# The last two weight units of each output projection taken together, chunk by chunk

## What was changed

In each output projection the units up to the last two are taken as before, one unit after the other. The last two (the last one alone in the mixers of the second block) are taken together: for each output chunk the tile of the second-last and then that of the last unit. The sums and the wait for the first chunk's follower keep their places between the chunks. Both units are marked as done after the last chunk.

```diff
--- before.py
+++ after.py
@@ -487,7 +487,7 @@
                 N, b, nk = c["N"], c["unit"], c["nk"]
                 hi, lo = (h_hi, h_lo) if kind in ("attn", "mix") else (u_hi, u_lo)
 
-                def one(j, i, k, start, stop):
+                def one(j, i, k, start):
                     u, s, _ = unit(b + j, i)
                     pe.wait_ge(S("lo_ready"), u + 1)
 
@@ -495,21 +495,32 @@
                     for d in range(DC):
                         if start and d == 4:
                             pe.wait_ge(S("gated"), c["hid"])
-                        mm = tile(pe, s, d, ps[:, out_bank(d), 0:N], hi[:, k, 0:N], lo[:, k, 0:N], start, stop)
-                        if stop:
-                            mm.then_inc(S("unit_done" if d == DC - 1 else "y_done"), 1)
-                            if d == 2 and follower[0] == "post":
-
-                                pe.wait_ge(S("gy_ready"), DC * follower[1]["post"] + 1)
-                            elif d == 2 and follower[0] == "pre2":
-                                pe.wait_ge(S("x_ready"), follower[1]["x"] + 1)
-                            if d >= 2 and follower[0] != "add":
-                                stat(follower[1], N, d - 2)
-                    if stop and follower[0] != "add":
+                        mm = tile(pe, s, d, ps[:, out_bank(d), 0:N], hi[:, k, 0:N], lo[:, k, 0:N], start, False)
+                    mm.then_inc(S("unit_done"), 1)
+
+                held = 1 if kind == "mix" else 2
+
+                def last_units():
+                    pe.wait_ge(S("lo_ready"), b + nk)
+                    pe.wait_ge(S("ulo_ready"), c["hid"] + 2)
+                    for d in range(DC):
+                        for k in range(nk - held, nk):
+                            mm = tile(pe, (b + k) % RING, d, ps[:, out_bank(d), 0:N], hi[:, k, 0:N], lo[:, k, 0:N],
+                                      False, k == nk - 1)
+                            if d == DC - 1:
+                                mm.then_inc(S("unit_done"), 1)
+                        if d < DC - 1:
+                            mm.then_inc(S("y_done"), 1)
+                        if d == 2 and follower[0] == "post":
+
+                            pe.wait_ge(S("gy_ready"), DC * follower[1]["post"] + 1)
+                        elif d == 2 and follower[0] == "pre2":
+                            pe.wait_ge(S("x_ready"), follower[1]["x"] + 1)
+                        if d >= 2 and follower[0] != "add":
+                            stat(follower[1], N, d - 2)
+                    if follower[0] != "add":
                         stat(follower[1], N, DC - 2)
                         stat(follower[1], N, DC - 1)
-                    if not stop:
-                        mm.then_inc(S("unit_done"), 1)
 
                 if kind == "gu_mod":
                     mod_transpose(pe, 1 if c["mod"] == MB else 3)
@@ -520,16 +531,17 @@
                 if kind not in ("gu", "gu_mod"):
                     pe.wait_ge(S("gated"), c["hid"])
                 for k in range(2):
-                    one(k, 0, k, k == 0, False)
+                    one(k, 0, k, k == 0)
                 if nk == FC:
                     with pe.Fori(0, (nk - 4) // 4) as i:
                         for j in range(4):
-                            one(2 + j, i, 4 * i + (2 + j), False, False)
+                            one(2 + j, i, 4 * i + (2 + j), False)
                     first = 2 + (nk - 4) // 4 * 4
                 else:
                     first = 2
-                for k in range(first, nk):
-                    one(k, 0, k, False, k == nk - 1)
+                for k in range(first, nk - held):
+                    one(k, 0, k, False)
+                last_units()
 
             def conv_pe(c):
                 N, b = c["N"], c["unit"]
```

## The program it belongs to

```python
def swiglu(h, w_gu, w_down):
    gu = h @ w_gu
    return (jax.nn.silu(gu[..., :D_FF]) * gu[..., D_FF:]) @ w_down

def adaln_out(x, y, g, gate, weight):
    return x + weight * gate * rmsnorm(y, g)

def ffn_sublayer(x, mod, k, g_pre, g_post, w_gu, w_down):
    h = adaln_in(x, g_pre, mod[k], mod[k + 1])
    return adaln_out(x, swiglu(h, w_gu, w_down), g_post, mod[k + 2], HALF_STEP)
...
def hybrid_layer(x, ...):
    x = x + 0.5 * swiglu_2(rmsnorm_2(x, ffn1_norm), ffn1_gate, ffn1_up, ffn1_down)
...
    y = jnp.concatenate([y_a, y_b.astype(x.dtype), y_c.astype(x.dtype), y_d], axis=-1) @ w_out
    x = x + y
    x = x + 0.5 * swiglu_2(rmsnorm_2(x, ffn2_norm), ffn2_gate, ffn2_up, ffn2_down)
    return x
```

## Baseline

| | |
|---|---|
| time, median of 3 runs | 3366.32 us (3365.25 to 3374.38) |
| span of the profiled execution | 3363.6 us |
| TensorE busy | 3036.8 us (90%) |
| VectorE busy | 1713.1 us (51%) |
| ScalarE busy | 1539.4 us (46%) |
| chain that ended last | TensorE 79%, VectorE 8%, ScalarE 5%, DMA 3% |
| the three matmuls of a tile (L336, L337, L338) on that chain | 23% each |
| weight loads | 794 of 512 KB, median 3.3 us to landing |

### One profiled run, no edit

One profiled execution on the slowest core, in us unless ns is written; L12 is line 12 of the kernel. 1 busy time (PEld: TensorE's weight loads), 2 busy tenths in 40 slices (PEclk: granted clock), 3 DMA queues, 4 the chain that ended last, 5 costly groups with the idle time before them and its releaser, 6 DMA issues.

```text
span 3363.6 us, 48549 instructions
## 1 busy us (share of the span) xinstructions
PE 3036.8 (90%) x17500; PEld 2494.5 (74%) x17500; DVE 1713.1 (51%) x2207; ACT 1539.4 (46%) x1990; POOL 607.3 (18%) x590
## 2 busy tenths in 40 slices
PE   5999997987999997999878799899859999996799
PEld 1677684665777775888653699899739999984799
DVE  4544325455444325222357554665775656577664
ACT  4544313333444224332245464655636556473463
POOL 0111101011111002220000120221612303061130
PEclk7999998998999998999989899999869999996899
DMA  6344421441444321222220255455305555540255
GB/s 240 129 162 161 134 94 63 155 134 50 160 161 161 113 90 53 94 96 97 75 88 1 69 184 189 139 186 186 107 1 166 184 165 185 171 164 26 94 187 169
DMA packets 118184, 427.44 MB, mean 127 GB/s; under 512 B 13266, under 2 KB 15554, under 8 KB 117586
## 3 DMA queue, kind: packets, MB, share of 16 engines
q1 hardware_dynamic: 115376, 417.38, 37.6%
q10 hardware_dynamic: 2722, 8.89, 0.7%
HBM read 424.09 MB, written 2.13 MB: 127 GB/s over the span
## 4 chain that ended last, share of the span: by engine, by line
PE 79%; DVE 8%; ACT 5%; DMA 3%; issue 3%; POOL 1%; ACTq 0%; SPq 0%; DVEq 0%; POOLq 0%
PE ps L336 23%; PE ps L337 23%; PE ps L338 23%; PE ps L348 3%; PE ps L464 3%; DMA raw<-wst 3%; ACT w_hi L322 1%; DVE w_lo L330 1%; PE ps L592 1%; DVE rstd L1193 1%; ACT hf L890 1%; PE ps L571 1%; DVE gy L1293 1%; ACT sq L863 1%; DVE xT L1296 1%
## 5 line engine op out<-in xcount | busy, mean ns | idle before, releaser
L330 DVE TENSOR_TENSOR w_lo<-raw,w_hi 128x1024 fp32r<-128x1024 f32 x794 | 995.2, 1256 | 1287.9 <-ACT w_hi L322 1286.2
L322 ACT ACTIVATE w_hi<-raw 128x1024 fp32r<-128x1024 f32 x794 | 836.8, 1056 | 955.9 <-DMA raw<-wst 933.4
L336 PE MATMUL ps<-h_hi,w_hi 128*128 128x256 f32 (+1 forms) x3696 | 1202.0, 325 | 75.0 <-DVE h_lo L1208 46.0
L337 PE MATMUL ps<-h_lo,w_hi 128*128 128x256 f32 (+1 forms) x3696 | 1191.3, 322 | 0.0
L338 PE MATMUL ps<-h_hi,w_lo 128*128 128x256 f32 (+1 forms) x3696 | 1190.7, 322 | 0.0
L336 PEld LDWEIGHTS ps<-h_hi,w_hi 128*128 128x128 f32 x3696 | 702.5, 190 | 170.1 <-issue 58.7
L337 PEld LDWEIGHTS ps<-h_lo,w_hi 128*128 128x128 f32 x3696 | 703.2, 190 | 57.5 <-issue 0.5
L338 PEld LDWEIGHTS ps<-h_hi,w_lo 128*128 128x128 f32 x3696 | 703.7, 190 | 55.7
L336 PE MATMUL ps<-u_hi,w_hi 128*128 (+2 forms) x1472 | 496.8, 337 | 5.2 <-DVE MOD L385 5.2
L337 PE MATMUL ps<-u_lo,w_hi 128*128 (+2 forms) x1472 | 480.7, 327 | 0.0
L338 PE MATMUL ps<-u_hi,w_lo 128*128 (+2 forms) x1472 | 480.6, 326 | 0.0
(11 more groups left out here) (264 smaller groups left out, 2092.2 us busy)
## 6 DMA issues: line engine op xcount, KB each, us to landing
raw<-wst SPq DMA_DIRECT2D x794, 512.0 KB, 3.3
mtab<-mixtabs ACTq DMA_DIRECT2D x2, 1280.0 KB, 7.1
xT<-xin ACTq DMA_DIRECT2D x1, 2048.0 KB, 13.5
atab<-attabs ACTq DMA_DIRECT2D x1, 1024.0 KB, 4.8
out<-xT SPq DMA_DIRECT2D x1, 1024.0 KB, 4.8
tabs<-ctabs ACTq DMA_DIRECT2D x1, 880.0 KB, 8.2
skew<-sqb ACTq DMA_DIRECT2D x1, 768.0 KB, 3.5
mod_rows<-modb ACTq DMA_DIRECT2D x36, 8.0 KB
```

The source lines that it names most:

```text
L322: act.activation(w_hi[:, s, :], raw[:, s, :], ACT.Copy).then_inc(S("hi_ready"), 1)
L330: dve.tensor_tensor(w_lo[:, s, :], raw[:, s, :], w_hi[:, s, :], ALU.subtract).then_inc(S("lo_ready"), 1)
L336: pe.matmul(psum, wh, hi, start=start, stop=False)
L337: pe.matmul(psum, wh, lo, start=False, stop=False)
```

## Measured

Change in run time: +0.98%.

| | before | after |
|---|---|---|
| time, median of 4 runs | 3370.31 us | 3401.92 us (3396.82 to 3406.18) |
| after to before | | 1.0098, 95% interval 1.0079 to 1.0118 |
| span of the profiled execution | 3363.6 us | 3404.4 us |
| TensorE busy | 3036.8 us | 3060.0 us |
| mean granted TensorE clock | 0.937 | 0.929 |

The granted clock is the share of TensorE's full speed that the chip granted; 1.00 is its upper level of 2.4 GHz, 0.50 its lower one of 1.2 GHz.

The account below looks back on a forecast made before the run. The prediction took the serial path to the norm, behind a gate that does not move, as the bound: 14 + 9 = 23 us for moved tiles, 4 us for slower matmuls, 2 us for late weights, giving 3395 us (3380 to 3412, 8 in 10).

Parts of the forecast that it names:

- the gate opens at a fixed moment: Before the norm: the first chunk's follower starts only after the weights two units ahead are split, at the same moment as before.
- five tiles move behind the gate: Output projections: five tiles join the serial path to the norm, 3.5 us per wide stage, 1.8 us per narrow, 23 us.
- the longer wait slows the matmuls behind it: Sums behind TensorE's wait before the norm: longer waits slow these matmuls, estimated at 4 us in all.
- the next stage's weights come late: End of each projection: the last two weight slots come free together, delaying the next stage's weights, 2 us in all.
- The rival: Before the norm: followers bound the end, wider spacing hides them, nine waits of up to 2 us go; 3350 us; faster 0.05.

## Looking back

### Why the prediction was right, and which terms were off

The main cause: before the norm TensorE has to wait, after the third output chunk, for the first chunk's follower (the first work that ScalarE and VectorE do on that chunk). With the change this follower starts only when ScalarE and VectorE have split the weights two units ahead; that moment is called the gate here. The change hardly moves the gate, but it leaves only six tiles between the release of the ring slot that these weights are loaded into and the wait, where there were eleven. So five tiles per stage run behind the gate, on the path to the norm, which cost 23 us in nine stages, and the longer wait lets TensorE's clock fall, which cost some 12 us more. The kernel took 1.0098 times as long (1.0079 to 1.0118; 3370.31 to 3401.92 us, 31.6 us more). The prediction was 29 us more, 3395 us, between 3380 and 3412 us. With the change kept and the wait alone moved behind the sixth chunk the kernel took 3368.14 us, 0.9985 of before (0.9969 to 1.0); with the change kept and only that split moved behind the norm it took 3351.82 us, 3.7 us more than the order of before with the same split, 3348.13 us. These runs show the cause from both sides.

Point by point:

- That the gate opens at a fixed moment: right in narrow stages, where the first sum came 2.16 us after the start of the last split before and 2.15 us after. In a wide stage it came somewhat sooner (3.28 and 2.93 us in the first, 3.30 and 2.06 us in the second). There ScalarE had been free before the first chunk was (it waited 0.24 us for it), and with the change the chunk was already waiting. So before the change the split did not hold the wide stages up at all: with that split put behind the norm in the old order they still waited 0.20 us. The prediction had left this out, and it makes the total about 2 us smaller.
- That five tiles move behind the gate, 14 us in four wide and 9 us in five narrow stages: right, mechanism and size. With the clock kept up by zeros multiplied during the wait, the first sum and the reciprocal lay 15.0 us apart in wide and 8.15 us in narrow stages; before, undisturbed, 11.5 and 6.4 us. That is 4 x 3.5 + 5 x 1.8 = 23 us. With the zeros the kernel was still 15.7 us slower than before, and not 23, because the kernel before had lost 6 us to the clock in these stages and the gate came 2 us earlier.
- That the longer wait slows the matmuls behind it, estimated at 4 us: right in kind, too small by a factor of about three. After a wait of 3.29 us the granted clock was 0.50, the lower level of 1.2 GHz, from 517 to 521 us, where it had been 1.00 before; multiplying zeros in the waits kept it at 1.00 there and brought 15 us back (3401.92 to 3386.52 us; 18 us between the first sums and reciprocals of the two traces). Before the change some narrow stages already lost to this (first sum to reciprocal 8.0 to 9.2 us in three of five instead of 6.4), 6 us in all, so that the net term is about 12 us by the traces: 35 us more between first sums and reciprocals, less the 23 us of tiles. The prediction took the effect from narrow stages alone; the wide ones had waited only 0.20 us and each lost 1.6 to 2.6 us anew. This is the term that the prediction mis-sized most.
- That the next stage's weights come late because the last two slots are freed together at the end, 2 us: not seen. With the second-last slot freed that late in the old order, the kernel took 3370.95 us, 0.9999 of before (0.9988 to 1.001).
- The rival, that wider spacing of the chunks hides the followers' work and takes nine waits away, giving 3350 us: it did not, because TensorE waited for the followers' start and not for their pace. With the split behind the norm the order of the change still has no gain, 3351.82 against 3348.13 us. The rival spoke of waits of up to 2 us; they were 0.20 us in wide and 2.90 to 3.92 us in narrow stages, 16.8 us in all, which does lead to 3350 us.

The mechanism and its largest term were right. That the sum of 29 us came so close to the 32 us measured is partly luck: the clock was about 8 us too small, while the late weights that did not show and the gate that came sooner, some 2 us each, cancel half of that.

The Trainium skill, page "TensorE: Matmul & The Clock Gate", Part 1, says that the throttled state is the default and that activity releases it, with two levels of 1.2 and 2.4 GHz. The trace agrees: 0.50 after standing still for 3.29 us, 1.00 when most of the same pause was filled with products of zeros. The same page of the Trainium skill, section "HAM oscillation — how this bites in real kernels", describes waits for a transfer that drop the clock so that the work behind them starts slow. The trace agrees for a wait on VectorE: the first two sums behind it stood 4.43 us apart, and 2.26 us once the clock was back; here that work is the serial path to the norm, where it can't be hidden.

### What to carry to other kernels

Before reordering work ahead of a wait, find what ends the wait: if that does not move, every piece of work taken from before it to behind it is paid in full, and a longer stand-still can cost half as much again through TensorE's clock (here 12 us on top of 23). Here what ended it was not the consumer of the result but work queued ahead of it on the same engines, a split of weights that was not yet needed; putting that behind the consumer brought the old order to 0.9923 of its time, a gain that no order of the tiles gave while the split stood in front. A wait that must stay can be filled with harmless matmuls to hold the clock (here 15 us).

### What was not expected of the hardware

How long TensorE stood still did not alone decide the clock behind it. Before the change a wait of 2.90 us was followed by sums 0.89 us apart (full speed), one of 2.99 us by 0.86 us, but one of 2.75 us by 1.53 us and one of 3.00 us by 1.63 us. Behind the second mixer of the second block, a stage whose order the change leaves alone, almost the same wait went both ways. Before:

```profile
3164.78 1.19 PE L464 MATMUL ps<-sq,tabs 128*128 128x256 f32 x2 [2.77 <-ACT sq L863]
...
3166.41 1.05 PE L464 MATMUL ps<-sq,tabs 128*128 128x256 f32 x2
```

and after:

```profile
3206.76 0.67 PE L464 MATMUL ps<-sq,tabs 128*128 128x256 f32 x2 [2.75 <-ACT sq L875]
...
3207.62 0.59 PE L464 MATMUL ps<-sq,tabs 128*128 128x256 f32 x2
```

And matmuls of a zero operand, 2.75 us of them in a wait, held the clock: the granted clock stayed at 1.00.
